# Two step orders of a hybrid transformer kernel are permuted

**Profile.** How to read it: one execution, slowest core, us unless ns; L and a number is a source line. 1 busy time by engine, 2 the same in 40 slices (tenths; PEclk the granted TensorE clock), 3 DMA queues, 4 the chain that set the end, 5 groups by cost and what they waited for, 6 DMA issues and landing times. The chain is left out here.

```text
span 1412.0 us, 19330 instructions
## 1 busy us (share of the span) xinstructions
PE 1323.9 (94%) x7954; PEld 1005.2 (71%) x7954; DVE 630.1 (45%) x1093; ACT 527.0 (37%) x885; POOL 67.2 (5%) x92
## 2 busy tenths in 40 slices
PE   5999989899999999999989889999999989999996
PEld 2777666676788888878866679998676566666663
DVE  2323564566233343478346875667413152222212
ACT  2356334444723232325563566443234121111112
POOL 0000002231000000011000230000000000000000
PEclk7999989999999999999999999999999999999998
DMA  9522120327122252224331103563331859999980
GB/s 386 195 82 90 64 116 31 149 91 269 60 90 90 94 203 91 90 98 146 126 117 60 61 31 135 191 216 145 108 119 60 357 201 380 397 415 403 419 362 32
DMA packets 34222, 238.97 MB, mean 169 GB/s; under 512 B 4304, under 2 KB 4432, under 8 KB 6224
## 3 DMA queue, kind: packets, MB, share of 16 engines
q1 hardware_dynamic: 34128, 237.66, 43.7%
HBM read 236.59 MB, written 1.05 MB: 168 GB/s over the span
## 5 line engine op out<-in xcount | busy, mean ns | idle before, releaser
L229 DVE TENSOR_TENSOR pieces_lo<-weight_ring,pieces_hi 128x1024 fp32r<-128x1024 f32 x154 | 187.7, 1223 | 283.0 <-ACT pieces_hi L221 282.7
L247 PE MATMUL proj<-h_hi,pieces_hi 128*128 128x512 f32 (+1 forms) x816 | 290.3, 356 | 5.9 <-DVE h_lo L1145 2.9
L248 PE MATMUL proj<-h_lo,pieces_hi 128*128 128x512 f32 (+1 forms) x816 | 284.9, 349 | 0.0
L249 PE MATMUL proj<-h_hi,pieces_lo 128*128 128x512 f32 (+1 forms) x816 | 283.4, 347 | 0.0
L221 ACT ACTIVATE pieces_hi<-weight_ring 128x1024 fp32r<-128x1024 f32 x158 | 165.3, 1053 | 95.9 <-PE score L249 50.7
L247 PEld LDWEIGHTS proj<-h_hi,pieces_hi 128*128 128x128 f32 x816 | 156.1, 191 | 36.8 <-issue 10.1
L248 PEld LDWEIGHTS proj<-h_lo,pieces_hi 128*128 128x128 f32 x816 | 156.3, 192 | 21.7 <-issue 2.0
L249 PEld LDWEIGHTS proj<-h_hi,pieces_lo 128*128 128x128 f32 x816 | 156.1, 191 | 20.2
L1943 PE MATMUL turn<-expert_parts,e_gathered 128*64 128x256 f32 x768 | 85.3, 379 | 0.8 <-DVE e_gathered L2132 0.8
L1943 PEld LDWEIGHTS turn<-expert_parts,e_gathered 128*64 128x64 f32 x768 | 55.9, 137 | 32.4 <-issue 7.3
L1078 ACT ACTIVATE l_merge_gate<-proj 128x512 f32<-128x512 f32 (+1 forms) x48 | 23.5, 490 | 125.4 <-PE proj L249 125.4
(11 more groups left out here) (440 smaller groups left out, 2033.8 us busy)
## 6 DMA issues: line engine op xcount, KB each, us to landing
weight_ring<-in_stream SPq DMA_DIRECT2D x110, 1024.0 KB, 4.8
expert_parts<-in_experts SPq DMA_DIRECT2D x70, 1024.0 KB, 11.0
weight_ring<-in_experts SPq DMA_DIRECT2D x26, 1024.0 KB, 11.0
l_rows<-in_rows SPq DMA_DIRECT2D x2, 768.0 KB, 15.6
l_y_attn<-in_ada_first SPq DMA_DIRECT2D x1, 1024.0 KB, 5.2
l_y_gla<-in_ada_first SPq DMA_DIRECT2D x1, 1024.0 KB, 7.3
l_y_sgu<-in_ada_first SPq DMA_DIRECT2D x1, 1024.0 KB, 8.2
l_q<-in_ada_first SPq DMA_DIRECT2D x1, 1024.0 KB, 10.1
```

The source lines that it names most:

```text
L229: eng.tensor_tensor(self.part(self.lo_ring[:, n % NPIECE, :], kind), self.raw(slot, c, kind), self.part(self.hi_ring[:, n % NPIECE, :], ki ...
L247: pe.matmul(out, sh, mh, start=start, stop=False)
L248: pe.matmul(out, sh, ml, start=False, stop=False)
L249: return pe.matmul(out, sl, mh, start=False, stop=stop)
```

**Old kernel.**

| what | value |
|---|---|
| time, median of 3 runs | 1413.81 us (1411.46 to 1414.19) |
| profiled execution | 1413.81 us, its span 1412.0 us |
| TensorE (PE) busy | 1323.9 us, 94% |
| VectorE (DVE) busy | 630.1 us, 45% |
| ScalarE (ACT) busy | 527.0 us, 37% |
| GpSimd (POOL) busy | 67.2 us, 5% |
| mean granted clock of TensorE | 0.976 |

**Task.**

```python
def trunk_layer(x, ctx, c, c_ctx, p, ang_r, ang_c, need_ctx):
    ...
    (a_q, a_k, a_v, a_g, g_q, g_k, g_v, g_af, g_ab, g_g,
     s_u, s_v, s_g, m_a, m_g, m_s) = jnp.split(h @ p['w_in'], pts, axis=-1)
    ...
    ql, kl, vl = gqa_project(a_q, a_k, a_v, p['q_norm'], p['k_norm'])
    ql = apply_axial_rope(ql, ang_r, ang_c)
    kl = apply_axial_rope(kl, ang_r, ang_c)
    ...
    y_attn = blocked_attention(ql, k_all, v_all) * jax.nn.silu(a_g)
    ...
    ol_f, _ = gla_scan(qlg, klg, vlg, gfl, s_f)
    ol_b, _ = gla_scan(flip(qlg), flip(klg), flip(vlg), flip(gbl), s_b)
    y_gla = gla_finish(ol_f + flip(ol_b), p['gla_o_norm'], x.dtype) * jax.nn.silu(g_g)
    y_sgu = sgu(s_u, s_v, p['sgu_ln_g'], p['sgu_ln_b'], p['sgu_w'], p['sgu_b']) * jax.nn.silu(s_g)

    def merge(ya, yg, ys, ga, gg, gs):
        m = (jax.nn.sigmoid(ga) * (ya @ p['w_br_attn'])
             + jax.nn.sigmoid(gg) * (yg @ p['w_br_gla'])
             + jax.nn.sigmoid(gs) * (ys @ p['w_br_sgu']))
        return m @ p['w_out']
```

**Patch.** The text of the two lists `ORDER_0` and `ORDER_1`, one for each layer, is replaced. They hold the same steps as before in another order; no instruction is added, removed or altered. All engines follow the new order.

```diff
--- before.py
+++ after.py
@@ -411,36 +411,36 @@
 
 
 ORDER_0 = """
-ag.0 ag.1 ak.0 gq.0 ag.2 ag.3 gq.1 gate.0 aq.0 stat.0 z.0 aq.1 z.1 aq.2 z.2 gk.0 stat.1 aq.3 z.3 stat.3 av.0
-stat.2 stat.4 rstd.1 rstd.0 rstd.2 rstd.3 gk.1 rstd.4 soft.0 gv.0 rot.2 rot.3 decay.0 rot.1 gv.1 rot.4 rot.0
-decay.1 vt.0 gv.2 score.0 key.0 keymul.0 gv.3 score.1 sums.0 turn.0 sv.0 sums.1 keyt.0 key.1 sv.1 keymul.1
-ada.0.4 turn.1 adat.0.4 sv.2 keyt.1 kv.0 kv.1 sv.3 svstat.0 kv.2 score.2 svn.0 pv.0 score.3 sg.0 sums.2 pv.1
-sg.1 diag.0 turn.2 diag.1 sums.3 turn.3 score.4 sg.2 sg.3 pv.2 diff.0 score.5 sums.4 turn.4 scale.0 diff.1
-pv.3 score.6 sums.5 sgsilu.0 pairs.0 diff.2 turn.5 scale.1 pv.4 scale.2 pairs.1 diff.3 su.0 score.7 sums.6
-turn.6 ada.0.5 adat.0.5 pairs.2 scale.3 score.8 sums.7 pv.5 mix.0 turn.7 pairs.3 score.9 diff.4 sums.8 diff.5
-scale.4 su.1 scale.5 pairs.4 pv.6 diff.6 ada.1.0 turn.8 adat.1.0 pv.7 turn.9 scale.6 score.10 pairs.5 pv.8
-diff.7 mix.1 su.2 scale.7 sums.9 pairs.6 diff.8 turn.10 scale.8 sums.10 pairs.7 score.11 ada.1.1 diff.9 pv.9
-sums.11 scale.9 adat.1.1 score.12 pairs.8 diff.10 turn.11 pv.10 score.13 scale.10 sums.12 mix.2 pairs.9
-diff.11 su.3 turn.12 pv.11 turn.13 scale.11 pairs.10 ada.1.2 diff.12 score.14 pv.12 scale.12 mix.3 sums.13
-adat.1.2 pairs.11 score.15 sums.14 diff.13 ada.1.3 pairs.12 scale.13 turn.14 sums.15 adat.1.3 ada.1.4 adat.1.4
-pv.13 pairs.13 turn.15 pv.14 ada.1.5 pv.15 adat.1.5 gg.0 query.0 ysplit.s.0 gg.1 out.0 silu.0 ysplit.s.2
-ysplit.s.1 ysplit.s.3 silu.1 out.1 ostat.1 ostat.0 gg.2 ostat.2 gg.3 orstd.1 orstd.2 orstd.0 ostat.3 orstd.3
-silu.3 merge_gate.s.0 silu.2
+ag.0 ag.1 ak.0 gq.0 ag.2 ag.3 gq.1 gate.0 aq.0 z.0 aq.1 stat.0 z.1 aq.2 z.2 z.3 gk.0 stat.1 aq.3 stat.3 av.0
+stat.4 stat.2 rstd.0 rstd.1 rstd.2 rstd.3 gk.1 soft.0 rstd.4 gv.0 rot.2 rot.3 decay.0 rot.1 rot.4 gv.1 rot.0
+decay.1 vt.0 gv.2 score.0 key.0 keymul.0 gv.3 sums.0 score.1 turn.0 sv.0 keyt.0 key.1 sums.1 sv.1 keymul.1
+ada.0.4 turn.1 adat.0.4 sv.2 keyt.1 kv.0 kv.1 sv.3 svstat.0 kv.2 score.2 svn.0 pv.0 score.3 sg.0 sums.2 sg.1
+pv.1 diag.0 turn.2 diag.1 sums.3 turn.3 sg.2 score.4 sg.3 pv.2 diff.0 score.5 sums.4 turn.4 scale.0 diff.1
+pv.3 score.6 sums.5 sgsilu.0 pairs.0 diff.2 scale.1 turn.5 pv.4 scale.2 pairs.1 diff.3 su.0 score.7 sums.6
+turn.6 ada.0.5 adat.0.5 pairs.2 scale.3 score.8 sums.7 pv.5 mix.0 turn.7 pairs.3 sums.8 diff.4 diff.5 scale.4
+score.9 su.1 scale.5 pairs.4 pv.6 diff.6 ada.1.0 turn.8 adat.1.0 pv.7 turn.9 scale.6 score.10 pairs.5 diff.7
+pv.8 mix.1 sums.9 su.2 scale.7 pairs.6 diff.8 turn.10 scale.8 sums.10 pairs.7 diff.9 pv.9 score.11 sums.11
+scale.9 ada.1.1 adat.1.1 score.12 pairs.8 diff.10 turn.11 sums.12 mix.2 pv.10 score.13 scale.10 pairs.9
+diff.11 su.3 turn.12 pv.11 turn.13 scale.11 pairs.10 diff.12 score.14 ada.1.2 adat.1.2 mix.3 pairs.11 scale.12
+pv.12 sums.13 score.15 sums.14 diff.13 ada.1.3 pairs.12 scale.13 turn.14 adat.1.3 pv.13 pairs.13 turn.15
+ada.1.4 sums.15 adat.1.4 pv.14 ada.1.5 pv.15 adat.1.5 gg.0 query.0 ysplit.s.0 gg.1 out.0 silu.0 ysplit.s.1
+ysplit.s.2 ysplit.s.3 silu.1 out.1 ostat.0 ostat.1 gg.2 ostat.2 ostat.3 gg.3 orstd.1 orstd.2 orstd.0 orstd.3
+silu.2 silu.3 merge_gate.s.0
 """
 
 
 ORDER_1 = """
-ak.0 gq.0 gq.1 gate.0 aq.0 z.0 aq.1 stat.1 z.1 aq.2 z.2 aq.3 stat.2 gk.0 gk.1 stat.4 z.3 stat.3 stat.0 soft.0
-rstd.1 rstd.2 rstd.3 rstd.4 rstd.0 av.0 rot.1 rot.4 rot.0 rot.2 rot.3 vt.0 decay.0 score.0 decay.1 key.0
-keymul.0 gv.0 gv.1 gv.2 keyt.0 gv.3 score.1 sums.0 sv.0 sums.1 key.1 turn.0 score.2 keymul.1 sv.1 sv.2 sv.3
-svstat.0 svn.0 keyt.1 kv.0 kv.1 kv.2 diag.0 sums.2 turn.1 pv.0 diag.1 diff.0 scale.0 score.3 diff.1 mix.0
-turn.2 scale.1 pairs.0 diff.2 pv.1 scale.2 sums.3 pairs.1 score.4 diff.3 pairs.2 scale.3 turn.3 mix.1 diff.4
-scale.4 pv.2 pairs.3 diff.5 score.5 pairs.4 diff.6 mix.2 sums.4 turn.4 scale.5 scale.6 mix.3 pv.3 pairs.5
-diff.7 score.6 scale.7 sums.5 pairs.6 diff.8 turn.5 scale.8 pv.4 pairs.7 diff.9 pairs.8 diff.10 scale.9
-score.7 sums.6 scale.10 pairs.9 turn.6 diff.11 pv.5 sums.7 scale.11 pairs.10 diff.12 scale.12 turn.7 pairs.11
-diff.13 scale.13 pv.6 pairs.12 pv.7 ysplit.s.1 ysplit.s.0 pairs.13 query.0 gg.0 gg.1 ysplit.s.3 silu.0 silu.1
-out.0 ysplit.s.2 out.1 ostat.0 ostat.1 gg.2 ostat.3 ostat.2 gg.3 orstd.0 orstd.2 orstd.1 orstd.3
-merge_gate.s.0 silu.3 silu.2
+ak.0 gq.0 gq.1 gate.0 aq.0 z.0 aq.1 z.1 aq.2 z.2 aq.3 stat.1 stat.2 z.3 stat.0 gk.0 gk.1 stat.3 stat.4 soft.0
+av.0 rstd.0 rstd.1 rstd.2 rstd.3 rstd.4 rot.1 rot.4 rot.0 rot.2 rot.3 vt.0 decay.0 score.0 decay.1 key.0
+score.1 keymul.0 gv.0 gv.1 gv.2 keyt.0 gv.3 sums.0 key.1 turn.0 score.2 sv.0 keymul.1 sv.1 sv.2 sv.3 svstat.0
+svn.0 keyt.1 kv.0 sums.1 sums.2 turn.1 kv.1 kv.2 diag.0 pv.0 diag.1 diff.0 scale.0 score.3 diff.1 mix.0 turn.2
+scale.1 pairs.0 diff.2 pv.1 scale.2 pairs.1 score.4 diff.3 sums.3 scale.3 pairs.2 mix.1 diff.4 turn.3 scale.4
+pv.2 pairs.3 diff.5 score.5 mix.2 pairs.4 diff.6 turn.4 sums.4 scale.5 scale.6 pv.3 pairs.5 diff.7 score.6
+mix.3 scale.7 sums.5 pairs.6 diff.8 turn.5 scale.8 pairs.7 pv.4 diff.9 scale.9 score.7 pairs.8 diff.10 sums.6
+scale.10 turn.6 pairs.9 diff.11 pv.5 scale.11 pairs.10 sums.7 diff.12 scale.12 turn.7 pairs.11 diff.13 pv.6
+scale.13 pairs.12 pv.7 pairs.13 query.0 ysplit.s.0 ysplit.s.1 gg.0 gg.1 silu.0 silu.1 ysplit.s.2 ysplit.s.3
+out.0 out.1 ostat.0 ostat.1 gg.2 ostat.2 ostat.3 gg.3 orstd.0 orstd.2 orstd.1 orstd.3 merge_gate.s.0 silu.3
+silu.2
 """
```

**After the run.** Change in run time: +1.0%.

The changed kernel took 1428.49 us (median of 6 runs, 1424.27 to 1430.92) against 1413.03 us, a ratio of 1.0102 with a 95% interval of 1.0089 to 1.0115: slower by 15.5 us between the medians. The ratio is that of the means, over all 32 executions of the changed kernel on record. Their median is 1426.5 us (1423.72 to 1431.19), so the loss is nearer to 14 us than to 15.5 us. The profiled execution of it took 1425.68 us and its span is 1423.9 us, 11.9 us over the span of before.

A forecast was written before the change was run, and what follows sets the result against it. With TensorE busy 94% of the span, only its idle time and lower-clock stretches in the mixing could change: -4 us idle, -2 us for one fewer clock drop, +3 us new waits gave -3 us, 1411 us, range 1402 to 1421.

The forecast's parts named there:

- The place: Mixing stretches, about 100 to 350 and 730 to 860 us: only TensorE's idle time and lower-clock stretches there can change.
- the credit for the moves: Both layers' mixing stretches: 2 us less idle in each, 4 us together, and one fewer clock drop, 2 us.
- The moves that it named as gains: Gate's products and reductions earlier; scores, sums and pairs spread differently over levels; other steps between kv.0 and kv.1.
- The wait for GpSimd's scaled keys: Second layer: the pairs wait for keys scaled by GpSimd, 4.6 us in 5 waits, in a chain of fixed length.
- The charge: 3 us added for waits that the new order makes, as rot.1 and rot.4 now follow each other.
- The other side: First layer: waits before products, 4 us, and two more clock drops, 4 us: 1422 us; slower by over 0.2% given 0.28.
- One reading behind it: First layer: after a 1.75 us wait products start 0.42 us apart, against about 0.23 later; about 2 us more for ten.

**Why the prediction was wrong.**

The prediction gave 1411 us, 2 us faster; the kernel took 1428.49 us, 15.5 us slower.

- **The place was right.** It said that only the two mixing stretches, where attention and gated linear attention are computed, can change, and that they change by waits of TensorE and by its clock. The tail behind the second layer's stretch took 571.8 us before and 571.3 us after, and of the 11.9 us between the two profiled spans 8.8 us are TensorE's busy time on the same 7954 matmuls and 3.1 us its idle time.
- **The step that failed is the credit for the moves.** It set down 2 us less idle time in each layer and one clock fall fewer, 2 us, without following any moved step through the other engines' queues. Between the two traces TensorE's idle time grew by 3.1 us and its busy time by 8.8 us instead. The moves that it named as gains have no gain to show: the second layer with all but two of its moves took 210.1 us, and 210.4 and 211.0 us with the old order. The wait for GpSimd's scaled keys did fall by 1.1 us, but the same products' wait for VectorE rose by 1.1 us, as its own remark, that moving a step mostly moves a wait, would have it.
- **The charge was put on the wrong steps.** It charged 3 us because two rotations now follow each other. In the first layer the waits in front of the rotations and of the value transposes behind them were 0.2 and 1.3 us before; after, the rotations waited 1.0 and 0.5 us and the transposes not at all: 1.5 us both times. The large costs were in steps that it did not look at.
- **The other side was named with the right mechanism and sized too small.** It gave 1422 us, by two clock falls behind two waits in the first layer. Such waits came (3.17 and 2.37 us, each with a slow stretch behind it in the changed kernel), but the second layer lost as much again: with its new order alone the kernel took 1421.1 us, with the first layer's alone 1422.2 us, against 1413.5 us.
- **One reading behind it was in part chance.** It took a wait of 1.75 us in the first layer, with products at half clock behind it, to show that a short wait costs twice. In another trace of the same order the same wait is followed by products at full clock, 0.23 us apart instead of 0.42.

The main cause is that a few moved steps put something slow of another engine between TensorE and its next step. In the second layer there are two, and they are all of its loss: with them taken back the changed kernel fell from 1428.5 (1426.5 over 32 runs) to 1420.9 us and the layer, from its start to the outputs of its gated linear attention, from 217.0 to 210.1 us.

1. ScalarE's eviction of the attention's value product stood ahead of the roots of the head norms. ScalarE idled 2.28 us for the product, then loaded a table (1.28 us) and took the roots, which before ran under that product. TensorE waited 3.81 us. This step was not moved alone.
2. The second score stood ahead of the four value products of the gated linear attention. It needs the banks of the first score, which are free only after VectorE's running sum, minimum and ScalarE's exponential. TensorE waited 3.3 us (4.2 us in other runs) with the value products standing behind it. Moved alone in the kernel before, this one step cost 2.7 us (ratio 1.0021, 1.0010 to 1.0033).

In the first layer, two modulation products came to stand side by side with the transposes of their rows. Between the two lies ScalarE's copy, behind two exponentials of a level and two of a score, so TensorE waited 3.17 and 2.37 us. Issued earlier again, the two products gave back 5.2 us of the loss (1428.5 to 1423.3 us, or 3.1 us against the 1426.5 us of 32 runs) and shortened the stretch, from the transposes of the layer's own last modulation row to the outputs of its gated linear attention, from 109.9 to 104.6 us; the old order takes 101.1 to 102.8 us. These four moves, two in each layer, put alone into the kernel before made it 10.1 us slower (1412.8 to 1422.9 us). That kernel has as many table loads as the kernel before; the whole change has seven fewer, so these 10.1 us do not come from the loads.

The wait is only part of each price. In the first layer's stretch, idle time grew from 6.69 to 9.67 us, while busy time on equal matmuls grew from 94.4 to 100.3 us, with the granted clock at 0.92 instead of 0.98. The records of the clock hold the values 1.0 and 0.5 and nothing between, the levels of 2.4 and 1.2 GHz. The Trainium skill, in "TensorE: Matmul & The Clock Gate", section "The HAM clock gate", says the same of the gate, that it is either at half or at full rate, and the traces agree. A clock of 0.92 over a stretch is thus some time at half rate.

The clock's part is not the same each time. With the four moves alone the second wait of the first layer, 2.37 us again, had no slow matmuls behind it, and the stretch took 108.0 us instead of 109.9 us.

Left open: 2 to 3.5 us of the first layer, where the kernel with the two products issued earlier shows a new wait of the scores of 2.2 us; 3 to 5 us between the four moves alone and the whole change; what the moved eviction costs by itself; and how often the clock falls behind such a wait.

**What to carry to other kernels.**

Where all engines walk through one list, a step that is moved for one engine is moved for all. Follow each moved step in the queue of the engine that must act between it and TensorE's next step, and ask what TensorE has left to do meanwhile: an independent product parked between a producer and its consumer hides up to its own length of the wait, and spares the slow matmuls that often came behind one here. Before crediting a rearrangement with anything, look for two bad forms: an eviction put ahead of work that doesn't need it, and a user of a bank put ahead of independent work while the bank is still held.

**What the runs showed of the hardware.**

The clock falls partly by chance. The kernel with the old order of the first layer reached the same step (the transposes of that layer's last modulation row) at 255.02 us in one trace and at 250.74 us in another. Some 2.9 of these 4.3 us arise in one place: in the first trace the matmuls behind a wait of 1.75 us ran at half clock up to 183.8 us and started 0.42 us apart. In the second, the same matmuls behind the same wait started 0.23 us apart:

```profile
176.33 1.02 PE L712 MATMUL turn<-consts,l_y_gla 128*128 128x2 f32 x8 [1.75 <-ACT l_probs_t L1043]
...
177.53 0.39 PE L248 MATMUL proj<-pieces_lo,h_hi 128*128 128x512 f32 x1
177.76 0.39 PE L249 MATMUL proj<-pieces_hi,h_lo 128*128 128x512 f32 x1
```

All eight traces have this wait. In five of them the clock was 1.00 from 174 to 188 us, in the other three 0.76 to 0.88: a wait of this length was followed by a fall of the clock in some executions and not in others. The tail behind the second layer's stretch, which no kernel here changed, took 571.77 and 571.30 us in two traces and 577.09 us in the kernel with only the second layer's order new:

```profile
845.12:1422.21 577.09, 549.16 (x3568) 405.66 (x3566) 206.66 (x377) 169.93 (x323) 0.00 (x0) 0.98 0.61 243
```

The extra 5 us are busy time on the same 3568 matmuls at a clock of 0.98 instead of 0.99. A difference of 3 to 5 us between two single spans proves nothing here. The length of a stretch between two fixed steps says more, when several kernels share it: the second layer in its old order took 210.4 and 211.0 us, and with both of its costly moves 215.8, 216.4, 217.0 and 217.9 us.
